# Weights of the second half of a decoder layer: two units of 128 rows loaded together, as rows of 8 KB

## Chip, cores and metric

The kernel runs on all 8 cores of one Trainium2 chip, in one launch, with no exchange between the cores. The metric is the device time of the slowest core, in microseconds (us); the time before is 215.57 us, the median of 3 runs (215.36 to 215.81).

## What is computed

One decoder layer on x of 512 tokens by 1024 columns, float32: an input projection feeds two attention branches (a latent one with rotary keys and a dilated one), each with a sigmoid gate of 1024 columns; the gated branches are merged, projected, normalised, and followed by a squared-ReLU MLP of width 4096.

```python
proj = x @ w_in
q_a, kv_a, k_r, qkv_d, gates = jnp.split(proj, SPLITS, axis=-1)
y_a = mla_attention(q_a, kv_a, k_r, g_q_a, w_uq, g_kv_a, w_ukv) @ w_o_mla
...
y_b = o_b.reshape(B, S, DIL_WIDTH) @ w_o_dil
g = jax.nn.sigmoid(gates.reshape(B, S, N_BRANCH, D) + b_gate)
mixed = (g[:, :, 0] * y_a + g[:, :, 1] * y_b) @ w_out
h = layer_norm(ALPHA * x + mixed, ln1_g, ln1_b)
f = jnp.square(jax.nn.relu(h @ w_ff1)) @ w_ff2
return layer_norm(ALPHA * h + f, ln2_g, ln2_b)
```

## The kernel before

Each core owns 64 of the 512 tokens and works out all of the layer for them; it computes keys and values for all tokens itself. So every core reads every weight once, 64 MB in all, and uses each for its 64 tokens.

The weights are cut into units. In the second half a unit is 128 rows of a matrix by 1024 columns: 16 units of the gates (`z`), 8 of the two output projections (`o`), 8 of the mixing projection (`out`), 32 of each MLP matrix (`ff1`, `ff2`). Such a unit costs the PE one call of `halves` (L900): two matmuls with 64 columns of stationary data, which fill the two halves of the 128 PSUM partitions, 512 columns each. The trace shows four records for one unit. Before these come the units of the values, keys and queries (`dv`, `kv`, `qa`, `dk`, `uq`, `dq`), and between the gates the two units `ukv`, whose four halves ScalarE and VectorE first split into a high and a low part (L469, L669).

`STEPS` lists by hand the order in which the steps run; `ORDER` adds the splits. Every engine walks this order and does its own part, with semaphores between them. `LOADS` is the list of loads, in the order in which the steps use them. All of them are issued by SP, one DMA per load (L398). 128 rows of 1024 float32 are 512 KB, one row of 4 KB per partition. A load goes to a slot: 24 slots of 4 KB per partition in `raw_loads`, and 21 more (`late_raw_loads_of_...`) where other tensors lay until they were done with. Load n + 45 or so takes the slot that came free n-th: `SLOT` and `BEFORE` (L168) are filled in the order in which units and splits end. Ahead of each load SP waits until the unit that used the slot last is done (`unit_done`, `w_low`, `pv_ps`); SP works strictly in order. A matmul waits for its own load alone (`landed`, L869).

`w_gate` and `w_ff1` are laid out on the host so that one unit is one contiguous block (`by_parts(..., 1)`); `w_o`, `w_out` and `w_ff2` are read from the matrices as they are, where 128 rows of 1024 columns are contiguous too.

At the end, the last unit of `ff2` is followed by the statistics of the rows (L795), three small matmuls, the normalisation, and the output.

```python
raw = sb("raw_loads", [P, NRAW, FB])
...
sp.dma_start(raw_place(u)[:, first:src.shape[1]], src[:, first:]).then_inc(raw_in[SLOT[n]], 16)
...
def landed(u):
    pe.wait_ge(raw_in[SLOT[LN[u]]], RAW_COUNT[u])
```

Of the kernel before, what the change touches and what calls it, by code (L numbers as in the profile page):

```python
# [36 lines left out]
PAIRS = HEADS // 2  # L37
# [5 lines left out]
C_DV, C_GATE = C_DQ + 2 * DW, C_DQ + 3 * DW  # L43
# [6 lines left out]
FB = 1024  # L50
NFB = DFF // FB
# [5 lines left out]
AT, _at = {}, 0  # L57
# [40 lines left out]
UNITS = [u for u in STEPS if u[0] in ("dv", "kv", "qa", "dk", "dq", "uq", "ukv", "z", "o", "out", "ff1", "ff2")]  # L98
UN = {u: n for n, u in enumerate(UNITS)}
# [8 lines left out]
NRING = 7  # L108
LAG = 1
AHEAD = NRING - LAG  # L110
NRAW, NLATE = 24, 21
LOADS, SPLITS = [], []
for _u in UNITS:
    if _u[0] == "dv":
        LOADS.append(("xdv", _u[1]))
        SPLITS.append(("x", _u[1]))
    elif _u[0] in ("kv", "dk"):
        if _u[1] % 2 == 0:
            LOADS.append((_u[0], _u[1] // 2))
    else:  # L120
        LOADS.append(_u)
    SPLITS += [i for i in ITEMS if i[:2] == _u]
LN = {u: n for n, u in enumerate(LOADS)}
SN = {u: n for n, u in enumerate(SPLITS)}
# [21 lines left out]
BY_PLACE = sorted(range(KD), key=place_of)  # L146


ORDER, _split = [], 0
# [14 lines left out]

AFTER_X, AFTER_RING, AFTER_VALUES, AFTER_LAST = range(0, 4), range(4, 13), range(13, 17), range(17, NLATE)
SLOT, BEFORE = list(range(NRAW)), [None] * NRAW  # L168
for _kind, _n in ORDER:
    _late = {("dk_end", 0): AFTER_X, ("latent", 2 * PAIRS - 1): AFTER_RING, ("pv", PAIRS - 1): AFTER_VALUES,  # L170
             ("pv", 2 * PAIRS - 1): AFTER_LAST}.get((_kind, _n), ())
    SLOT += [NRAW + _s for _s in _late]
    BEFORE += [None for _s in _late]
    if _kind == "split" and load_of(SPLITS[_n])[2]:
        SLOT.append(SLOT[LN[load_of(SPLITS[_n])[0]]])
        BEFORE.append(SPLITS[_n])
    elif _kind == "unit" and UNITS[_n] in LN and UNITS[_n][0] not in ("kv", "dk", "ukv"):
        SLOT.append(SLOT[LN[UNITS[_n]]])
        BEFORE.append(UNITS[_n])


def tokens_of(core):
# [39 lines left out]
def layer_kernel(nc, a, out):  # L222
    st, early, late_keys = ExitStack(), ExitStack(), ExitStack()
    with st:
        def sb(name, shape, dt=F32, stack=st):
            return stack.enter_context(nc.sbuf_tensor(name, shape, dt))

        def sem(name):
            return st.enter_context(nc.semaphore(name))


        raw = sb("raw_loads", [P, NRAW, FB])
        xo = sb("x_own", [P, KD, OWN])
        ot = sb("attention_out_t", [P, 2 * PAIRS, OWN])
        zraw = sb("projection_halves", [P, 2, FB])
# [75 lines left out]
        w_high, w_low, xo_set, unit_done = (sem(n) for n in ("w_high", "w_low", "xo_set", "unit_done"))  # L311
# [11 lines left out]
        pv_ps, o_set = sem("pv_ps"), sem("o_set")  # L323
# [7 lines left out]
        def load(u):  # L331

            kind, n = u
            packed = {"xdv": "xdv", "kv": "w_kv", "dk": "w_dk", "qa": "w_qa", "dq": "w_dq", "uq": "w_uq", "ukv": "w_ukv", "z": "w_gate", "ff1": "w_ff1"}
            if kind in packed:
                return a[packed[kind]][n]
            if kind == "o":
                return a[("w_o_dil", "w_o_mla")[n // PAIRS]][0][n % PAIRS * P:(n % PAIRS + 1) * P, :]
            k = BY_PLACE[n] if kind == "out" else n
            return a[{"out": "w_out", "ff2": "w_ff2"}[kind]][0][k * P:(k + 1) * P, :]  # L340

        def own_tile(buf, tile):

# [5 lines left out]
            RAW_COUNT[u] = _count[SLOT[n]]  # L349

        def raw_place(u):
            slot = SLOT[LN[u]]
            if slot < NRAW:
                return raw[:, slot, :]
            for places, buf in ((AFTER_X, late_x), (AFTER_RING, late_r), (AFTER_VALUES, late_v), (AFTER_LAST, late_k)):
                if slot - NRAW in places:
                    first = (slot - NRAW - places.start) * FB
                    return buf[:, first:first + FB]

        def parts(split):  # L360

            u, columns, _ = load_of(split)
            src = raw_place(u)[:, columns]
            if split[0] == "x":
                return src, xt[:, split[1], 0, :], xt[:, split[1], 1, :]
            slot, w = RN[split] % NRING, columns.stop - columns.start
            return src, ring[:, slot, 0, 0:w], ring[:, slot, 1, 0:w]
# [7 lines left out]
        @block.sync  # L375
        def _(sp):
            for n, u in enumerate(LOADS):
                if BEFORE[n] in SN:
                    sp.wait_ge(w_low, SN[BEFORE[n]] + 1)
                    if BEFORE[n][0] == "dv":  # L380
                        sp.wait_ge(xo_set, BEFORE[n][1] + 1)
                elif BEFORE[n] is not None:
                    sp.wait_ge(unit_done, UN[BEFORE[n]] + 1)
                elif SLOT[n] - NRAW in AFTER_X:
                    sp.wait_ge(unit_done, UN[("dk", KD - 1)] + 1)
                elif SLOT[n] - NRAW in AFTER_RING:
                    sp.wait_ge(unit_done, UN[("ukv", 1)] + 1)
                elif SLOT[n] - NRAW in AFTER_VALUES:
                    sp.wait_ge(pv_ps, PAIRS)
                elif SLOT[n] - NRAW in AFTER_LAST:  # L390
                    sp.wait_ge(pv_ps, 2 * PAIRS)
                src = load(u)
                first = 0
                if n == 0:

                    first = S
                    sp.dma_start(raw_place(u)[:, 0:S], src[:, 0:S]).then_inc(x0_in, 16)
                sp.dma_start(raw_place(u)[:, first:src.shape[1]], src[:, first:]).then_inc(raw_in[SLOT[n]], 16)  # L398
                if u == ("xdv", KD - 1):
                    sp.dma_start(cst[:, :], a["const"]).then_inc(cst_in, 16)  # L400
            for c in range(2):
                cs = slice(c * S // 2, (c + 1) * S // 2)
                sp.wait_ge(rows_set, 2 + c)
                sp.dma_start(out[:, cs], rows[0:OWN, 1, cs]).then_inc(out_done, 16)
            sp.wait_ge(out_done, 64)
# [455 lines left out]
        def _(pe):  # L861
# [4 lines left out]
                pe.wait_ge(w_low, SN[item] + 1)  # L866
                return RN[item] % NRING

            def landed(u):  # L869
                pe.wait_ge(raw_in[SLOT[LN[u]]], RAW_COUNT[u])  # L870

            def three(out_, stationary, moving, first, last):
# [27 lines left out]
            def halves(stationary, u, columns, acc, first, last):  # L900

                w = (columns.stop - columns.start) // 2
                for c in range(2):
                    at = columns.start + c * w
                    ins = nc.tensor.matmul(acc[c * OWN:(c + 1) * OWN, 0:w], stationary, raw_place(u)[:, at:at + w], start=first, stop=last)  # L905
                return ins

            def own_pair(i, u, w):

                landed(u)  # L910
                for n in range(2):
# [15 lines left out]
            def uq(m):  # L927
                if m == 0:
                    pe.wait_ge(qat_set, NQL)
                    pe.wait_ge(kvt_low, 2)  # L930
                landed(("uq", m))
                return halves(qat[:, m, :], ("uq", m), slice(0, 2 * QL), bank[6], m == 0, m == NQL - 1)

            def rows_1024(stationary, u, acc, first, last):

                landed(u)
                return halves(stationary, u, slice(0, FB), acc, first, last)
# [273 lines left out]
                    gain()  # L1211


WEIGHTS = ["w_o_mla", "w_o_dil", "w_out", "w_ff2"]


def by_parts(w, parts):

    return np.ascontiguousarray(w.reshape(-1, parts, P, w.shape[1]).transpose(0, 2, 1, 3).reshape(-1, P, parts * w.shape[1]))
# [43 lines left out]
```

## Time and profile before

| | |
|---|---|
| median of 3 runs | 215.57 us (215.36 to 215.81) |
| the profiled execution's own time | 216.06 us |
| its span, first to last instruction, slowest core (core 7) | 214.1 us |
| spans of the other cores | 211.7 to 213.2 us (core 1: 212.6) |
| PE busy | 189.5 us, 89% of the span |
| DVE, ACT, POOL busy | 59.9, 60.8, 17.3 us |
| bytes read by a core | 64.08 MB |
| SP's DMA queue | 92.6% of 16 engines' span |

The profile is that of the slowest core. In the slices of the span a digit is tenths of busy time. The DMA share is that of 16 DMA engines: 1.00 means that all 16 had a packet in work all the time (neighbouring packets of an engine overlap by a few ns, so that 1.01 can occur). A packet is one row of a DMA, and each DMA adds a packet of 4 bytes on each engine, which signals its end. The granted clock of the PE has two levels, 1.2 GHz (0.5) and 2.4 GHz (1.0).

### The profile page before, as it was taken

What the parts mean: (1) busy time and instruction counts of PE and PEld (TensorE: products, weight loads), DVE (VectorE), ACT (ScalarE), POOL (GpSimd) and SP (SyncE); (2) the same over time, 40 slices, a digit from 0 to 9 for tenths busy, and PEclk for the clock granted to TensorE, in tenths of its full rate; (3) what the DMA queues carried; (4) which work ended last, traced back from release to release, by engine and by line L of the source; (5) the groups of instructions that cost most, each with busy time, mean ns of one, the idle gap of its engine ahead of it and who ended that gap; (6) DMA issues with size and microseconds to landing.
All of it is one profiled execution on the core that took longest, in us unless ns stands there. A gap on an engine that the chain in (4) does not pass through costs nothing.

```text
span 214.1 us, 2709 instructions; the slowest of 8 cores (211.7 to 214.1 us)
## 1 busy us (share of the span) xinstructions
PE 189.5 (89%) x1065; PEld 105.1 (49%) x1065; DVE 59.9 (28%) x133; ACT 60.8 (28%) x131; POOL 17.3 (8%) x28
## 2 busy tenths in 40 slices
PE   3399999999999999999998897799999999767570
PEld 0289898899885684444353543233333533111120
DVE  0279806564622106253242303400000000000013
ACT  3167505673500277142329400211121110000000
POOL 0082100000900034000000000000000000000000
PEclk9999999999999999999999999699999999999976
DMA  4999999999999999999999999999999999999601
GB/s 94 253 327 332 306 321 342 318 313 328 332 340 328 323 326 308 323 323 334 342 311 336 330 322 317 314 324 315 342 342 325 341 334 322 302 320 354 223 15 49
DMA packets 18917, 64.51 MB, mean 301 GB/s; under 512 B 2261, under 2 KB 2647, under 8 KB 18906
## 3 DMA queue, kind: packets, MB, share of 16 engines
q1 hardware_dynamic: 18448, 64.12, 92.6%
q10 hardware_dynamic: 458, 0.23, 0.4%
q8 instruction: 8, 0.13, 0.2%
q14 instruction: 3, 0.02, 0.0%
HBM read 64.08 MB, written 0.26 MB: 301 GB/s over the span
## 4 chain that ended last, share of the span: by engine, by line
PE 76%; DMA 12%; ACT 5%; DVE 3%; issue 2%; DVEq 0%; SPq 0%; ACTq 0%
PE bank L905 39%; PE bank L874 25%; DMA raw_loads<-in_w_ff 9%; DMA raw_loads<-in_xdv 3%; PE bank L1091 2%; PE bank L1081 2%; PE bank L1105 1%; ACT kv_then_probabilities L552 1%; PE bank L1148 1%; PE bank L1174 1%; DVE bn_statistics L795 1%; PE bank L1073 1%; ACT L552 1%; PE bank L1127 1%; ACT gates_t L577 1%
## 5 line engine op out<-in xcount | busy, mean ns | idle before, releaser
L874 PE MATMUL bank<-weight_parts,x_t 128*128 128x288 f32 (+1 forms) x168 | 30.9, 346 | 3.9 <-DVE weight_parts L669 3.9
L874 PEld LDWEIGHTS bank<-weight_parts,x_t 128*128 128x128 f32 x168 | 27.2, 194 | 8.9 <-DVE weight_parts L669 5.5
L905 PE MATMUL bank<-raw_loads,hidden_t 128*64 128x512 f32 x72 | 19.3, 656 | 5.3 <-DMA raw_loads<-in_w_ff 5.3
L795 DVE BATCH_NORM_STATS2 bn_statistics<-bank 128x6 f32<-128x512 f32 x2 | 1.4, 698 | 78.0 <-PE bank L905 78.0
L669 DVE TENSOR_TENSOR weight_parts<-raw_loads,weight_parts 128x512 fp32r<-128x512 f32 (+1 forms) x28 | 18.0, 674 | 16.0 <-ACT weight_parts L469 16.0
L905 PE MATMUL bank<-raw_loads,x_own 128*64 128x512 f32 (+2 forms) x128 | 22.2, 480 | 0.0
L469 ACT ACTIVATE weight_parts<-raw_loads 128x512 fp32r<-128x512 f32 (+1 forms) x28 | 15.1, 570 | 17.4 <-PE bank L874 4.7
L874 PE MATMUL bank<-x_t,weight_parts 128*128 128x384 f32 x96 | 17.8, 340 | 0.0
L874 PEld LDWEIGHTS bank<-x_t,weight_parts 128*128 128x128 f32 x96 | 16.5, 188 | 0.9 <-issue 0.9
L905 PE MATMUL bank<-raw_loads,h_t 128*64 128x512 f32 x68 | 15.4, 595 | 0.0
L905 PEld LDWEIGHTS bank<-raw_loads,hidden_t 128*64 128x64 f32 x72 | 4.7, 143 | 19.6 <-DMA raw_loads<-in_w_ff 13.6
L589 ACT ACTIVATE deviation<-bank,deviation 128x1 f32<-128x1 f32 x2 | 0.5, 261 | 46.3 <-DVE deviation L802 46.3
L905 PEld LDWEIGHTS bank<-raw_loads,x_own 128*64 128x64 f32 x128 | 8.2, 136 | 7.9 <-issue 6.4
L437 POOL TENSOR_SCALAR q_a_then_bias<-distance,attention_constants 128x384 f32<-128x384 f32 x4 | 5.9, 1482 | 48.8 <-PE bank L1008 28.1
L905 PE MATMUL bank<-late_raw_loads_of_ring,h_t 128*64 128x512 f32 x32 | 8.5, 693 | 1.4 <-DVE h_t L812 1.4
L905 PE MATMUL bank<-late_raw_loads_of_ring,hidden_t 128*64 128x512 f32 x36 | 8.6, 601 | 1.4 <-DMA late_raw_loads_of_ring<-in_w_ff 1.2
L905 PEld LDWEIGHTS bank<-raw_loads,h_t 128*64 128x64 f32 x68 | 4.8, 137 | 8.8 <-issue 8.8
L606 ACT ACTIVATE projection_halves<-bank 128x512 f32<-128x512 f32 x4 | 2.4, 598 | 17.8 <-PE bank L905 17.8
L669 DVE TENSOR_TENSOR x_t<-raw_loads,x_t 128x512 fp32r<-128x512 f32 x8 | 5.6, 700 | 6.3 <-ACT x_t L469 6.2
L610 ACT ACTIVATE hidden_t<-bank 128x512 f32<-128x512 f32 x4 | 2.4, 597 | 15.0 <-PE bank L1174 15.0
L905 PE MATMUL bank<-raw_loads,mixed_t 128*64 128x512 f32 x28 | 6.6, 594 | 0.0
L469 ACT ACTIVATE x_t<-raw_loads 128x512 fp32r<-128x512 f32 x8 | 5.0, 631 | 4.1 <-DMA raw_loads<-in_xdv 4.1
(170 smaller groups left out, 205.5 us busy)
## 6 DMA issues: line engine op xcount, KB each, us to landing
raw_loads<-in_w_ff SPq DMA_DIRECT2D x35, 512.0 KB, 19.5
late_raw_loads_of_ring<-in_w_ff SPq DMA_DIRECT2D x17, 512.0 KB, 19.2
raw_loads<-in_w_gate SPq DMA_DIRECT2D x16, 512.0 KB, 19.0
raw_loads<-in_xdv SPq DMA_DIRECT2D x7, 512.0 KB, 11.8
raw_loads<-in_w_out SPq DMA_DIRECT2D x7, 512.0 KB, 20.1
raw_loads<-in_w_dk SPq DMA_DIRECT2D x4, 512.0 KB, 17.1
raw_loads<-in_w_dq SPq DMA_DIRECT2D x4, 512.0 KB, 18.2
raw_loads<-in_w_o_dil SPq DMA_DIRECT2D x4, 512.0 KB, 19.8
```

What stands on the lines that cost most here:

```text
L437: nc.gpsimd.tensor_scalar(bias[:, j % 2, :], distance[:, 0:DKEYS], const("slope")[:, j:j + 1], None, ALU.mult).then_inc(pchain, 1)
L469: nc.scalar.activation(high, src, copy).then_inc(w_high, 1)
L552: nc.scalar.activation(prob[:, n, 0:w], src, ACT.Exp, bias=nm[:, n:n + 1], scale=factor, accum_out=rs[:, n:n + 1]).then_inc(exp_set, 1)
L577: nc.scalar.activation(zt[:, e, :], zt[:, e, :], ACT.Sigmoid).then_inc(gate_set, 1)
L606: nc.scalar.activation(zraw[:, b % 2, 0:S], bank[6 + b % 2][:, :], ACT.Relu).then_inc(f_read, 1)
L610: nc.scalar.activation(ff[:, b * FT:(b + 1) * FT, :].rearrange("p k n -> p (k n)"), bank[5 - b % 2][:, :], ACT.Square).then_inc(f_set, 1)
L669: nc.vector.tensor_tensor(dst, src, high.bitcast(F32), ALU.subtract).then_inc(signal, 1)
L795: link(nc.vector.bn_stats(bns[:, n, :], bank[2][:, :]))
L874: ins = nc.tensor.matmul(out_, stationary(s), moving(m), start=first and n == 0, stop=last and n == 2)
L905: ins = nc.tensor.matmul(acc[c * OWN:(c + 1) * OWN, 0:w], stationary, raw_place(u)[:, at:at + w], start=first, stop=last)
L1081: ins = nc.tensor.matmul(bank[n][to:to + 64, 0:w], q[head, 2 * in_half + half_of, :], k[head, j, :], start=g < PAIRS, stop=True)
L1091: ins = nc.tensor.transpose(bank[2 + g % 2][:, t * P:(t + 1) * P], prob[:, g % 2, t * P:(t + 1) * P], ident[:, :])
```

## The change

The loads of `z`, `o`, `out`, `ff1` and `ff2` bring two units each. On the host all these matrices are laid out in blocks of 128 rows of 8 KB, a row of the one unit beside the row of the other (`by_parts(..., 2)`), and a load goes to two slots side by side, 8 KB per partition. `load_at` tells which load brings a unit, and at which column. Only the last two units of `ff2` stay single loads of 512 KB (kind `last`), read out of the two halves of their block. The slots are now 24 and 20; a table (`FREE_AT`, `FREED_BY`) gives each load the slot, or the even pair of slots, that comes free first in the order of the steps, and SP waits for both former users. The buffer `raw_loads` has the same size; a late buffer loses one slot. The 96 units of these kinds took 96 loads and take 49. The steps of the compute engines and their order are the same.

```diff
-NRAW, NLATE = 24, 21
+NRAW, NLATE, NSINGLE = 24, 20, 2
+PAIRED = ("z", "o", "out", "ff1", "ff2")
+def load_at(unit):
+    kind, n = unit
+    if kind == "ff2" and n >= KF - NSINGLE:
+        return ("last", n - (KF - NSINGLE)), 0
+    return ((kind, n // 2), n % 2 * FB) if kind in PAIRED else (unit, 0)
...
-    else:
-        LOADS.append(_u)
+    elif load_at(_u)[0] not in LOADS:
+        LOADS.append(load_at(_u)[0])
...
+SIZE = [2 if u[0] in PAIRED else 1 for u in LOADS]
+SLOT, BEFORE = [], []
+for _n, _u in enumerate(LOADS):
+    _s = min(range(0, NRAW + NLATE, SIZE[_n]), key=lambda s: (max(FREE_AT[s:s + SIZE[_n]]), s))
+    _all = range(_s, _s + SIZE[_n])
+    SLOT.append(_s)
+    BEFORE.append([FREED_BY[s] for s in _all])
+    for s in _all:
+        FREE_AT[s], FREED_BY[s] = DONE_AT[_u]
...
-        raw = sb("raw_loads", [P, NRAW, FB])
+        raw = sb("raw_loads", [P, NRAW * FB])
...
+            if kind == "last":
+                return a["w_ff2"][(KF - NSINGLE + n) // 2][:, n % 2 * FB:(n % 2 + 1) * FB]
+            packed = {"xdv": "xdv", "z": "w_gate"}
+            return a[packed.get(kind, "w_" + kind)][n]
...
-                if BEFORE[n] in SN:
-                    sp.wait_ge(w_low, SN[BEFORE[n]] + 1)
...
+                for freed_by, slot in zip(BEFORE[n], range(SLOT[n], SLOT[n] + SIZE[n])):
+                    if freed_by in SN:
+                        sp.wait_ge(w_low, SN[freed_by] + 1)
...
-            def landed(u):
+            def landed(unit):
+                u = load_at(unit)[0]
                 pe.wait_ge(raw_in[SLOT[LN[u]]], RAW_COUNT[u])
...
+                brought, offset = load_at(u)
                 for c in range(2):
-                    at = columns.start + c * w
-                    ins = nc.tensor.matmul(acc[c * OWN:(c + 1) * OWN, 0:w], stationary, raw_place(u)[:, at:at + w], start=first, stop=last)
+                    at = offset + columns.start + c * w
+                    ins = nc.tensor.matmul(acc[c * OWN:(c + 1) * OWN, 0:w], stationary, raw_place(brought)[:, at:at + w], start=first, stop=last)
...
-    shared["w_gate"] = np.concatenate([by_parts(w_in[:, C_GATE + b * D:C_GATE + (b + 1) * D], 1) for b in range(2)])
+    shared["w_gate"] = np.concatenate([by_parts(w_in[:, C_GATE + b * D:C_GATE + (b + 1) * D], 2) for b in range(2)])
+    shared["w_o"] = np.concatenate([by_parts(np.asarray(inputs[name])[0], 2) for name in ("w_o_dil", "w_o_mla")])
+    shared["w_out"] = by_parts(np.asarray(inputs["w_out"])[0].reshape(KD, P, D)[BY_PLACE].reshape(D, D), 2)
+    shared["w_ff2"] = by_parts(np.asarray(inputs["w_ff2"])[0], 2)
```

The queue of SP between the first gates and the first output projection, before:

```order
L398 DMA raw_loads<-in_w_gate 128x1024 [waits xo_set,w_low] x2
L398 DMA raw_loads<-in_w_gate 128x1024 [waits w_low]
L398 DMA raw_loads<-in_w_ukv 128x1024 [waits xo_set,w_low] x2
L398 DMA raw_loads<-in_w_gate 128x1024 [waits w_low]
L398 DMA raw_loads<-in_w_gate 128x1024 [waits xo_set,w_low] x2
L398 DMA raw_loads<-in_w_gate 128x1024 [waits w_low] x4
L398 DMA raw_loads<-in_w_gate 128x1024 [waits unit_done] x4
L398 DMA raw_loads<-in_w_gate 128x1024 [waits w_low] x2
L398 DMA raw_loads<-in_w_o_dil 128x1024 [waits w_low]
```

and now:

```order
L413 DMA raw_loads<-in_w_gate 128x2048 [waits xo_set,w_low]
L413 DMA raw_loads<-in_w_gate 128x2048 [waits w_low,xo_set]
L413 DMA raw_loads<-in_w_ukv 128x1024 [waits xo_set,w_low] x2
L413 DMA raw_loads<-in_w_gate 128x2048 [waits xo_set,w_low]
L413 DMA raw_loads<-in_w_gate 128x2048 [waits w_low]
L413 DMA raw_loads<-in_w_gate 128x2048 [waits unit_done] x2
L413 DMA raw_loads<-in_w_gate 128x2048 [waits xo_set,w_low]
L413 DMA raw_loads<-in_w_gate 128x2048 [waits unit_done,w_low]
L413 DMA raw_loads<-in_w_o 128x2048 [waits unit_done]
```

Four gate units now go ahead of `ukv` where three did, and the seventh gate load (`z.12`, `z.13`) waits for the last split of `ukv.1`.

The end of the same queue, before:

```order
L398 DMA late_raw_loads_of_x<-in_w_ff 128x1024 [waits unit_done]
L398 DMA raw_loads<-in_w_ff 128x1024 [waits unit_done] x7
L398 DMA late_raw_loads_of_ring<-in_w_ff 128x1024 [waits unit_done] x9
L398 DMA raw_loads<-in_w_ff 128x1024 [waits unit_done] x11
L404 DMA out_y<-rows 64x256 [waits rows_set] x2
```

and now:

```order
L413 DMA raw_loads<-in_w_ff 128x2048 [waits unit_done] x4
L413 DMA late_raw_loads_of_ring<-in_w_ff 128x2048 [waits unit_done] x4
L413 DMA raw_loads<-in_w_ff 128x2048 [waits unit_done] x6
L413 DMA late_raw_loads_of_values<-in_w_ff 128x1024 [waits unit_done] x2
L419 DMA out_y<-rows 64x256 [waits rows_set] x2
```

The last 28 loads of one unit are now 14 loads of two, and the two that close the queue still bring one unit each.

## Rows read from the trace of the kernel before

**Rows 1.** The page: DMA share in 40 slices, SP's queue (q1).
```profile
DMA  4999999999999999999999999999999999999601
...
q1 hardware_dynamic: 18448, 64.12, 92.6%
```
**Rows 2.** The page's DMA issues: KB each, median us from issue to landing.
```profile
raw_loads<-in_w_gate SPq DMA_DIRECT2D x16, 512.0 KB, 19.0
```
**Rows 3.** Stretches of core 7: busy us (instructions), then clock, DMA share, GB/s.
```profile
160.00:180.00 20.00, 20.00 (x106) 8.01 (x104) 0.00 (x0) 1.79 (x3) 0.00 (x0) 1.00 1.00 335
...
200.00:205.00 5.00, 3.44 (x12) 0.82 (x12) 0.00 (x0) 0.00 (x0) 0.00 (x0) 0.80 0.34 138
```
**Rows 4.** The stretch 160 to 180 us on cores 0, 1, 2 and 3.
```profile
core 0: us, PE busy (x) PEld busy (x) DVE busy (x) ACT busy (x) POOL busy (x), PEclk, DMA share, GB/s
...
160.00:180.00 20.00, 20.00 (x106) 8.02 (x104) 0.00 (x0) 1.79 (x3) 0.00 (x0) 1.00 1.00 337
...
core 1: us, PE busy (x) PEld busy (x) DVE busy (x) ACT busy (x) POOL busy (x), PEclk, DMA share, GB/s
...
160.00:180.00 20.00, 20.00 (x108) 8.01 (x106) 0.00 (x0) 2.39 (x4) 0.00 (x0) 1.00 1.01 338
...
core 2: us, PE busy (x) PEld busy (x) DVE busy (x) ACT busy (x) POOL busy (x), PEclk, DMA share, GB/s
...
160.00:180.00 20.00, 20.00 (x106) 8.01 (x104) 0.00 (x0) 1.79 (x3) 0.00 (x0) 1.00 1.00 320
...
core 3: us, PE busy (x) PEld busy (x) DVE busy (x) ACT busy (x) POOL busy (x), PEclk, DMA share, GB/s
...
160.00:180.00 20.00, 20.00 (x106) 8.02 (x104) 0.00 (x0) 2.39 (x4) 0.00 (x0) 1.00 1.00 319
```
**Rows 5.** DMA view, core 7, from 20 to 40 us, then from 60 to 200.
```profile
DMA packets 2107, 6.46 MB, mean 323 GB/s; under 512 B 233, under 2 KB 233, under 8 KB 2106
...
q1 hardware_dynamic: 2106, 6.45, 98.7%
...
DMA packets 12538, 45.71 MB, mean 326 GB/s; under 512 B 1397, under 2 KB 1399, under 8 KB 12531
...
q1 hardware_dynamic: 12523, 45.59, 100.1%
```
**Rows 6.** DMA view, core 7, stretches of 1 ns with one packet: 4 KB, 8 KB, completion.
```profile
q1 hardware_dynamic: 1, 0.00, 993.8%
...
q14 instruction: 1, 0.01, 1931.2%
...
q1 hardware_dynamic: 1, 0.00, 56.2%
```
**Rows 7.** Timeline of PE on core 1 at the end: start, us, records, wait.
```profile
181.67 7.89 PE L905 MATMUL bank<-late_raw_loads_of_ring,hidden_t 128*64 128x512 f32 x36
189.39 1.03 PE L905 MATMUL bank<-raw_loads,hidden_t 128*64 128x512 f32 x4
...
204.63 1.08 PE L905 MATMUL bank<-raw_loads,hidden_t 128*64 128x512 f32 x4 [0.22 <-DMA raw_loads<-in_w_ff]
```
**Rows 8.** Timeline of PE on core 7 at the end.
```profile
201.35 1.08 PE L905 MATMUL bank<-raw_loads,hidden_t 128*64 128x512 f32 x4 [1.50 <-DMA raw_loads<-in_w_ff]
202.63 4.49 PE L905 MATMUL bank<-raw_loads,hidden_t 128*64 128x512 f32 x12 [0.21 <-DMA raw_loads<-in_w_ff]
```
**Rows 9.** Timelines of ACT, DVE, PE and SP, core 7, around the splits of ukv.
```profile
53.54 1.16 ACT L469 ACTIVATE weight_parts<-raw_loads 128x512 fp32r<-128x512 f32 x2 [3.47 <-DMA raw_loads<-in_w_ukv]
54.60 0.70 ACT L514 ACTIVATE q_a_t<-bank,columns 128x64 f32<-128x64 f32 x3
...
54.20 3.62 DVE L669 TENSOR_TENSOR weight_parts<-raw_loads,weight_parts 128x512 fp32r<-128x512 f32 x4 [3.16 <-ACT weight_parts L469]
...
57.30 2.16 PE L905 MATMUL bank<-raw_loads,q_a_t 128*64 128x384 f32 x12
...
38.37 19.38 SPq L398 DMA_DIRECT2D raw_loads<-in_w_gate  x13
```

More of the change, by code:

```diff
@@ L163 @@
         _split_to(RN[_step] + AHEAD)
[L167 to L173, printed above, removed]
-    if _kind == "split" and load_of(SPLITS[_n])[2]:
[L175 to L179, printed above, removed]
+AFTER_X, AFTER_RING, AFTER_VALUES, AFTER_LAST = range(24, 28), range(28, 36), range(36, 40), range(40, 44)
+LATE = {("dk_end", 0): AFTER_X, ("latent", 2 * PAIRS - 1): AFTER_RING, ("pv", PAIRS - 1): AFTER_VALUES, ("pv", 2 * PAIRS - 1): AFTER_LAST}
+FREE_AT, FREED_BY = [-1] * NRAW + [None] * NLATE, [None] * (NRAW + NLATE)
+DONE_AT = {}
+for _at, (_kind, _n) in enumerate(ORDER):
+    for _s in LATE.get((_kind, _n), ()):
+        FREE_AT[_s] = _at
+    if _kind == "split" and load_of(SPLITS[_n])[2]:
+        DONE_AT[load_of(SPLITS[_n])[0]] = _at, SPLITS[_n]
+    elif _kind == "unit" and load_at(UNITS[_n])[0] in LN and UNITS[_n][0] not in ("kv", "dk", "ukv"):
+        DONE_AT[load_at(UNITS[_n])[0]] = _at, UNITS[_n]
+SIZE = [2 if u[0] in PAIRED else 1 for u in LOADS]
[7 more added lines that the diff above has]
+        FREE_AT[s], FREED_BY[s] = DONE_AT[_u]
 def tokens_of(core):
@@ L333, in load @@
             kind, n = u
[L334 to L340, printed above, removed]
+            if kind == "last":
+                return a["w_ff2"][(KF - NSINGLE + n) // 2][:, n % 2 * FB:(n % 2 + 1) * FB]
+            packed = {"xdv": "xdv", "z": "w_gate"}
+            return a[packed.get(kind, "w_" + kind)][n]
         def own_tile(buf, tile):
@@ L351, in raw_place @@
         def raw_place(u):
[L352 to L358, printed above, removed]
+            slot, width = SLOT[LN[u]], SIZE[LN[u]] * FB
+            for places, buf in ((range(NRAW), raw), (AFTER_X, late_x), (AFTER_RING, late_r), (AFTER_VALUES, late_v), (AFTER_LAST, late_k)):
+                if slot in places:
+                    first = (slot - places.start) * FB
+                    return buf[:, first:first + width]
         def parts(split):
@@ L377, in _ @@
             for n, u in enumerate(LOADS):
-                if BEFORE[n] in SN:
-                    sp.wait_ge(w_low, SN[BEFORE[n]] + 1)
[L380 to L391, printed above, removed]
+                for freed_by, slot in zip(BEFORE[n], range(SLOT[n], SLOT[n] + SIZE[n])):
+                    if freed_by in SN:
+                        sp.wait_ge(w_low, SN[freed_by] + 1)
+                        if freed_by[0] == "dv":
+                            sp.wait_ge(xo_set, freed_by[1] + 1)
+                    elif freed_by is not None:
+                        sp.wait_ge(unit_done, UN[freed_by] + 1)
+                    elif slot in AFTER_X:
+                        sp.wait_ge(unit_done, UN[("dk", KD - 1)] + 1)
+                    elif slot in AFTER_RING:
+                        sp.wait_ge(unit_done, UN[("ukv", 1)] + 1)
+                    elif slot in AFTER_VALUES:
+                        sp.wait_ge(pv_ps, PAIRS)
+                    elif slot in AFTER_LAST:
+                        sp.wait_ge(pv_ps, 2 * PAIRS)
                 src = load(u)
@@ L1211, in _ @@
                     gain()
-WEIGHTS = ["w_o_mla", "w_o_dil", "w_out", "w_ff2"]
 def by_parts(w, parts):
@@ L1226 @@
     x = np.asarray(inputs["x"])[0]
-    shared = {name: np.ascontiguousarray(inputs[name]) for name in WEIGHTS}
+    shared = {}
     w_in = np.asarray(inputs["w_in"])[0]
@@ L1232 @@
     w_dv = by_parts(w_in[:, C_DV:C_GATE], 1)
-    shared["w_gate"] = np.concatenate([by_parts(w_in[:, C_GATE + b * D:C_GATE + (b + 1) * D], 1) for b in range(2)])
+    shared["w_gate"] = np.concatenate([by_parts(w_in[:, C_GATE + b * D:C_GATE + (b + 1) * D], 2) for b in range(2)])
+    shared["w_o"] = np.concatenate([by_parts(np.asarray(inputs[name])[0], 2) for name in ("w_o_dil", "w_o_mla")])
+    shared["w_out"] = by_parts(np.asarray(inputs["w_out"])[0].reshape(KD, P, D)[BY_PLACE].reshape(D, D), 2)
+    shared["w_ff2"] = by_parts(np.asarray(inputs["w_ff2"])[0], 2)
     w_ff1 = np.asarray(inputs["w_ff1"])[0]
-    shared["w_ff1"] = np.concatenate([by_parts(w_ff1[:, b * FB:(b + 1) * FB], 1) for b in range(NFB)])
+    shared["w_ff1"] = np.concatenate([by_parts(w_ff1[:, b * FB:(b + 1) * FB], 2) for b in range(NFB)])
     w_ukv = np.asarray(inputs["w_ukv"]).reshape(KVL, HEADS, NOPE + VD)
```

## The prediction, made before the change was run

> **What bounds the kernel now.** I read the DMA side first. In the slices of the page [rows 1] the DMA digits are 9 from the second slice (5.4 us) to the 37th, which ends at 198 us: the 16 engines always have a packet in work. Loads land 19.0 us after their issue [rows 2], while at 325 GB/s a load of 512 KB (0.524 MB) takes 1.61 us, so some 12 loads lie in the queue at any time. A queue that is never dry and engines that never rest: the loads set the pace, if somebody waits for them at the end. The timelines of PE show that [rows 7, 8]. On core 1 PE works without a gap until 189.39 us, 9 units (36 records) in 7.89 us, 0.877 us each; from then on it waits before every unit for a DMA of `w_ff`, one unit each 1.6 us, to the last one at 204.63. What comes after the last unit (statistics, normalisation, output; core 7's span ends 7.0 us after its last unit) is not touched. So the time is: the start, 64 MB through the DMA engines, one unit of PE, and that tail.
>
> **What a packet costs.** From 60 to 200 us all data are rows of 4 KB; 45.59 MB in 12,523 packets less 1,397 completions is 4.10 KB a row, and 140 us x 16 engines x 1.001 / 11,126 rows is 201 ns a row [rows 5]. A packet of 4 KB that nothing disturbs takes 159 ns: the stretch of 1 ns with one packet reads 993.8% of 16 engines, 9.938 x 16 [rows 6]. The last packets on core 7, when most engines are done, come to the same: 138 GB/s at a share of 0.34 is 406 GB/s at full share, 161 ns a row [rows 3]. So of 201 ns some 42 are waiting. For what? From 160 to 180 us cores 0 and 1 move 337 and 338 GB/s, cores 2 and 3 move 320 and 319 [rows 4], all with every engine busy and with the same instructions. Neighbours agree within 1 GB/s and the pairs differ by 18, so a good part of the waiting is for something that two cores share.
>
> **The change, part by part.**
> *Rows.* 94 of the 96 units come as rows of 8 KB: 47 loads of 128 rows, 8 rows on each of the 16 engines, 376 rows where 752 were. The trace holds a packet of 8 KB, an instruction fetch: 1931.2% of 16 engines for 1 ns, 309 ns [rows 6]. Two rows of 4 KB take 318, so 9 ns go per pair: 376 x 9 = 3.4 us per engine.
> *Completions.* 47 loads fewer are 47 packets of 9 ns fewer on each engine (56.2% [rows 6]): 0.4 us.
> Together 3.8 us, if the engines alone set the rate. That is one end. At the other end the shared limit gives it all back as waiting: 0 us. Longer rows could also hurt at that limit; no row shows it, so I leave 0.5% of the 152 us (49.3 MB at 325 GB/s) for it, 0.8 us, an estimate. The row nearest to the question is the stretch from 20 to 40 us, where the rows are shorter: 6.45 MB in 2,106 less 233 packets, 3.44 KB a row, 323 GB/s at 98.7% busy [rows 5]. Per byte, 4.10 KB against 3.44 gains 0.9% in rate, which would be 10 ns a row, but nothing per busy engine (168.6 ns a row of 3.44 KB and 201.4 of 4.10 are both 0.049 ns per byte). The two readings lie at the two ends; I take the middle, **-1.9 us**.
> The Trainium skill ("HBM Reference", Specifications) says that two cores share one memory stack and get some 358 GB/s each. The trace agrees that pairs go together, at 319 to 338 [rows 4]. By that page, as an estimate, at most another 10% of rate is to be had from better rows, 14 us of the 152, and nothing where the stack is already the limit.
> *Slots and SP's queue.* A pair needs two slots, and SP waits for both in order. Most loads wait for units 44 slots back, 71 us of loading (44 x 1.61), and PE is never that far behind, since it ends up waiting for the loads. The tightest place is the seventh gate load (`z.12`, `z.13`), which now waits for the last split of `ukv.1`: DVE ends that at 54.20 + 3.62 = 57.8 us [rows 9]. Before, 13 gate loads were issued in 19.38 us from 38.37 on [rows 9], `z.12` tenth, about 51.8. So its issue comes 6 us later out of a lead of 19.0 [rows 2]; the queue holds 13 us of work then and does not run dry. Price 0. Were the cover gone, each us without loads would cost 1 us.
> *ukv lands later.* Four gate units lie ahead of it in place of three, 1.6 us. ACT already waits 3.47 us for it, to 53.54, and behind that wait stand the copies of `q_a_t`, done at 55.3; PE uses them at 57.30 [rows 9]. With 1.6 us more they are done at 56.9, still ahead of it. If not, PE has slack at the end: it waits for DMA before each unit there. Price 0.
> *The landing of pairs.* Until PE begins to wait (189.39 us on core 1 [rows 7]) units lie ready before their use, alone or in pairs. At the end PE gets two units every 3.2 us in place of one every 1.6. The last pair (`ff2.28`, `ff2.29`) is complete when unit 29 was, at 202.6 on core 7; units 30 and 31 follow 1.28 us apart (201.35, 202.63 [rows 8]), the last at 205.1. At full clock four units from 202.6 on need 3 x 0.877 + 1.08 = 3.7 us, to 206.3; before, the last unit alone ended at 205.1 + 1.08 = 206.2. Price **+0.1 us**; without the two single loads it would be a unit more.
> *Sum.* -1.9 + 0.1 = -1.8 us on the profiled execution's 216.06 us. Its slowest core fell to the lower clock at the end (0.80 from 200 to 205 us [rows 3]), which the median of the runs, 0.49 us lower, need not contain. So 215.57 - 1.8 = **213.8 us**, its own range 212.0 to 214.9.
>
> **Rivals.**
> *No change.* The limit is the one that two cores share, and shorter packets only wait longer: 215.57 + 0.1 = 215.7 us. For it: the pairs of cores [rows 4], and the equal time per byte of 3.44 and 4.10 KB rows. Against it: of the 201 ns of a row 159 are the engine's own, and that part shrinks. If the DMA cuts rows of 8 KB in two, only the completions go, which is the same case; the 8 KB packet [rows 6] speaks against it. The Trainium skill ("DMA: Bandwidth & Descriptors", SWDGE vs HWDGE vs iDMA) wants packets of at most 4096 B; by that the longer row brings nothing, and the 309 ns are the only row here that speaks of it. Chance 0.18.
> *Far more.* The 42 ns of waiting come once per row, whatever its length. Then an engine saves 376 x (42 + 9) = 19 us, and PE becomes the bound. From 189.39 us core 1 has 11 units left (its waits lie 1.5 us apart to 204.63 [rows 7]); without waits they need 11 x 0.877 = 9.6 us and end at 199.2, where they now end at 205.7, 6.5 earlier. Span 212.6 - 6.5 = 206.1, 8.0 under the slowest: 207.6 us. Against it: rows of 3.44 KB would then have been 3 to 4% slower per byte than those of 4.10, and they are not [rows 5]. Chance 0.12.
> *Slower, by PE's clock.* In the end PE works 1.96 us (0.877 + 1.08) and rests 1.2, twice as long a rest as now. On core 7 the clock already falls in this stretch: granted 0.80 from 200 to 205, and its last three units take 4.49 us in place of 2.8 [rows 3, 8]. If the clock falls to 1.2 GHz on one core ahead of the last four units, each takes 1.75 us, and they end at 202.63 + 7.0 = 209.6, 2.5 later than the 207.1 of the profiled run: 218.0 us without a gain in rate, 216.2 with the forecast's. It decides from a gain under 2.5 us on. For it: one core in eight shows it, and the slowest core counts. Against it: seven do not. With the case in which long rows move worse, chance 0.22.
>
> **How the numbers follow.** Forecast 0.48, no change 0.18, far more 0.12, slower 0.22. A measurement of this kernel can tell 0.2% (0.43 us) from no change. Faster by more than that hold the forecast and "far more", 0.60; within it 0.18; slower 0.22. The range must reach from the nearer half of "far more" to the clock's case with the forecast's gain: 210.0 to 216.6, which leaves out the rest of those two cases, some 0.18.
>
> **What would show it.** Right: SP's queue has 8 KB packets and some 6,800 packets fewer (47 x (128 + 16) = 6,768), still a share near 1.00 to 200 us, and 328 to 331 GB/s from 60 to 200 us in place of 326; PE begins to wait for DMA near where it did and the last unit starts some 2 us earlier. No change: 326 GB/s with fewer packets. Far more: over 340 GB/s, and PE without waits to the last unit. Slower: a granted clock under 1.0 from 195 us on, and last units of 1.75 us. A DMA share under 0.95 between 60 and 80 us would show that the slots run out, which I price at nothing.

## The result, and the profile after

| | before | after |
|---|---|---|
| median of the runs, us | 215.69 (215.36 to 216.34, 4 runs) | 212.88 (212.00 to 213.80, 4 runs) |
| profiled execution, us | 216.06 | 213.80 |
| its slowest core's span, us | 214.1 | 211.8 |
| packets on SP's queue (that core) | 18,448 | 11,680 |

The ratio is 0.9859, with a 95% interval from 0.9833 to 0.9885: faster by 1.4%, some 3.0 us (2.8 by the two medians). Two later measurements of the same kernel gave 0.9825 [0.9794, 0.9856] and 0.9839 [0.9808, 0.9871]. All ratios, here and below, are taken among executions in the usual state, while the medians hold also the few in which a die or a core ran slower, so that a ratio need not be the quotient of two medians.

The page after, DMA share in 40 slices, the packets of the core, and SP's queue:

```profile
DMA  5899999999999999999999999999999999999401
...
DMA packets 12149, 64.50 MB, mean 305 GB/s; under 512 B 1509, under 2 KB 1895, under 8 KB 6122
...
q1 hardware_dynamic: 11680, 64.12, 91.6%
```

The same 64.12 MB went in 11,680 packets, 6,768 fewer than in [rows 1], to the packet the number predicted. The digits still stay at 9 until the 37th slice, which ends at 196 us.

The DMA view from 60 to 180 us, where all loads of the changed kind flow, core 2 of the kernel after:

```profile
DMA packets 5537, 40.30 MB, mean 336 GB/s; under 512 B 621, under 2 KB 623, under 8 KB 625
...
q1 hardware_dynamic: 5522, 40.18, 99.5%
```

and the same stretch on core 7 of the kernel before:

```profile
DMA packets 10779, 39.31 MB, mean 328 GB/s; under 512 B 1200, under 2 KB 1202, under 8 KB 10772
...
q1 hardware_dynamic: 10764, 39.20, 100.0%
```

The packets under 512 B are completions; the rest of the queue's packets are rows. After: 5,522 less 621 rows, 120 us x 16 engines x 0.995 / 4,901 = 389.8 ns each. Before: 1,920 us x 1.000 / 9,564 = 200.8 ns, 401.6 for two. On these two cores a pair of rows became 11.8 ns cheaper at the same full share; 376 pairs make 4.4 us. They are not quite typical. Over the eight cores the rate from 60 to 180 us is 325 to 329 GB/s before and 334 to 336 after, and the packets of all cores from 80 to 180 us took 199.6 ns in the mean before and 389.8 after (389.3 and 388.1 in the two later profiles). That is 9 to 11 ns a pair, or 3.5 to 4.2 us.

PE's timeline at the end, core 1 after, which answers to [rows 7]:

```profile
185.29 5.32 PE L922 MATMUL bank<-raw_loads,hidden_t 128*64 128x512 f32 x24
190.88 1.94 PE L922 MATMUL bank<-raw_loads,hidden_t 128*64 128x512 f32 x8 [0.27 <-DMA raw_loads<-in_w_ff]
194.41 1.94 PE L922 MATMUL bank<-raw_loads,hidden_t 128*64 128x512 f32 x8 [1.60 <-DMA raw_loads<-in_w_ff]
196.87 1.94 PE L922 MATMUL bank<-raw_loads,hidden_t 128*64 128x512 f32 x8 [0.52 <-DMA raw_loads<-in_w_ff]
198.63 1.89 PE L922 MATMUL bank<-late_raw_loads_of_values,hidden_t 128*64 128x512 f32 x8
```

The first wait of the same core before was this:

```profile
190.68 1.08 PE L905 MATMUL bank<-raw_loads,hidden_t 128*64 128x512 f32 x4 [0.27 <-DMA raw_loads<-in_w_ff]
```

PE begins to wait where it did (at 190.6 us, before at 190.4) and then takes two units (8 records) at a time; the last two need no wait of their own. Loading is still what ends last. On the median core the last load has landed at 201.4 us, against 204.7 before; in two more profiled executions of the same kernel at 200.8 and 201.05. So the loads end 3.3 to 3.9 us earlier.

The windows 160 to 180 and 200 to 205 us of core 2, the slowest after (columns as in [rows 3]):

```profile
160.00:180.00 20.00, 20.00 (x106) 8.01 (x104) 0.00 (x0) 2.39 (x4) 0.00 (x0) 1.00 1.00 342
200.00:205.00 5.00, 4.89 (x16) 1.26 (x12) 0.06 (x1) 0.00 (x0) 0.00 (x0) 0.68 0.02 8
```

and its PE timeline there:

```profile
195.68 1.94 PE L922 MATMUL bank<-raw_loads,hidden_t 128*64 128x512 f32 x8 [0.43 <-DMA raw_loads<-in_w_ff]
199.54 3.43 PE L922 MATMUL bank<-raw_loads,hidden_t 128*64 128x512 f32 x8 [1.92 <-DMA raw_loads<-in_w_ff]
202.75 2.14 PE L922 MATMUL bank<-late_raw_loads_of_values,hidden_t 128*64 128x512 f32 x8
```

On this core the granted clock fell to the lower level after a rest of 1.92 us (the mean from 200 to 205 us is 0.68): its last pair took 3.43 us where 1.94 is usual, the last two units 2.14 where core 1 took 1.89. That is 1.7 us, and it makes core 2 the slowest: 211.8 us, where the next is 210.6. A rest of 1.60 us on core 1 was followed by no fall.

### The profile page after: what moved, and what is told of

It reads as the page before. It is cut to its first block, busy times and chain, and to the rows that moved or that the text cites. A ratio compares the mean times of both kernels' runs of the same rounds, so it can differ in the third digit from the quotient of the medians.

```text
span 211.8 us, 2705 instructions; the slowest of 8 cores (207.5 to 211.8 us)
## 1 busy us (share of the span) xinstructions
PE 189.9 (90%) x1065; PEld 107.7 (51%) x1065; DVE 59.9 (28%) x133; ACT 61.2 (29%) x131; POOL 17.5 (8%) x28
## 3 DMA queue, kind: packets, MB, share of 16 engines
q1 hardware_dynamic: 11680, 64.12, 91.6%
## 4 chain that ended last, share of the span: by engine, by line
PE 68%; DMA 20%; ACT 5%; DVE 3%; issue 2%; DVEq 0%; SPq 0%; ACTq 0%
PE bank L922 31%; PE bank L890 26%; DMA raw_loads<-in_w_ff 16%; DMA raw_loads<-in_xdv 3%; PE bank L1108 2%; PE bank L1098 2%; PE bank L1122 1%; ACT kv_then_probabilities L567 1%; DVE bn_statistics L810 1%; PE bank L1165 1%; PE bank L1090 1%; ACT L567 1%; PE bank L1191 1%; PE bank L1144 1%; ACT gates_t L592 1%
## 5 line engine op out<-in xcount | busy, mean ns | idle before, releaser
L890 PE MATMUL bank<-weight_parts,x_t 128*128 128x288 f32 (+1 forms) x168 | 32.2, 356 | 4.8 <-DVE weight_parts L684 4.8
L890 PEld LDWEIGHTS bank<-weight_parts,x_t 128*128 128x128 f32 x168 | 28.4, 202 | 10.0 <-DVE weight_parts L684 6.4
L922 PE MATMUL bank<-raw_loads,hidden_t 128*64 128x512 f32 x80 | 20.3, 637 | 3.3 <-DMA raw_loads<-in_w_ff 3.3
L484 ACT ACTIVATE weight_parts<-raw_loads 128x512 fp32r<-128x512 f32 (+1 forms) x28 | 15.6, 572 | 18.1 <-PE bank L890 10.0
L890 PEld LDWEIGHTS bank<-x_t,weight_parts 128*128 128x128 f32 x96 | 16.5, 188 | 0.9 <-issue 0.9
L922 PE MATMUL bank<-raw_loads,h_t 128*64 128x512 f32 x64 | 14.3, 594 | 0.0
L922 PEld LDWEIGHTS bank<-raw_loads,hidden_t 128*64 128x64 f32 x80 | 5.9, 141 | 15.4 <-issue 11.3
L922 PE MATMUL bank<-late_raw_loads_of_ring,h_t 128*64 128x512 f32 x24 | 7.3, 772 | 1.4 <-DVE h_t L827 1.4
L922 PE MATMUL bank<-late_raw_loads_of_ring,hidden_t 128*64 128x512 f32 x32 | 7.0, 592 | 0.0
L890 PE MATMUL bank<-kv_t,weight_parts 128*128 128x512 f32 x24 | 6.0, 400 | 0.0
(172 smaller groups left out, 209.5 us busy)
```

The costliest lines, as they stand in the source:

```text
L484: nc.scalar.activation(high, src, copy).then_inc(w_high, 1)
L890: ins = nc.tensor.matmul(out_, stationary(s), moving(m), start=first and n == 0, stop=last and n == 2)
```

## The experiments

Four theories stood against each other. **Rows**: each row costs an engine some 9 ns beside its bytes, so what counts is the number of rows. **Loads**: the number of DMAs and completions counts. **Place**: what counts is that more adjacent memory is read at a time, however it is cut. **Shared limit**: what an engine saves comes back as waiting. Every kernel but one computes what the changed kernel does; the one that adds work says so. The diffs are against the changed kernel and show the lines that matter; "..." marks what is left out.

**The change again.**

> The changed kernel once more, for comparison on the same chip. All theories: 212.9 us, ratio 0.986 to the kernel before, 331 to 340 GB/s from 60 to 180 us.

Measured: 212.29 us, 0.9825 [0.9794, 0.9856]. The gain repeats, and is rather larger.

**The same 49 loads, rows of 4 KB** (rows_4k). The two halves of a row go to slots that are not neighbours; the memory that a load reads is the same block.

```diff
...
+                if SIZE[n] == 2:
+                    sp.dma_start(pair_place(u), src.rearrange("p (h f) -> p h f", h=2)).then_inc(raw_in[SLOT[n]], 16)
+                    continue
...
```

> The changed kernel with its blocks in memory, its 49 loads and its order of slots; only the two halves of an 8 KB row go to places that are not side by side, so each load is 256 rows of 4 KB. Theory rows (what a packet costs beside its bytes, once per row): the gain goes, 215.6 us, 326 GB/s from 60 to 180 us. Theory loads (fewer loads and completions, more bytes in the queue): the gain stays, 212.9 us. Theory place (longer contiguous stretches of memory per engine): the gain stays, 212.9 us.

Measured: 216.24 us, 1.0021 [0.9996, 1.0047]. The whole gain is gone. Its DMA view from 60 to 180 us, core 6:

```profile
DMA packets 10127, 39.10 MB, mean 326 GB/s; under 512 B 600, under 2 KB 602, under 8 KB 10120
...
q1 hardware_dynamic: 10112, 38.98, 99.2%
```

The completions are the changed kernel's (600 against 621), the rows are those of before: 1,920 us x 0.992 / 9,512 = 200.2 ns each. Loads and place kept, the row halved, and no gain: both theories fall.

**Two DMAs per pair, partitions 0 to 63 and 64 to 127** (half_loads), meant to double the number of loads at rows of 8 KB.

```diff
...
+                if SIZE[n] == 2:
+                    for c in range(2):
+                        rows_of = slice(c * P // 2, (c + 1) * P // 2)
+                        sp.dma_start(raw_place(u)[rows_of, :], src[rows_of, :]).then_inc(raw_in[SLOT[n]], 16)
+                    continue
```

> The changed kernel with each load of two units issued as two DMAs of 64 partitions, 512 KB each, in rows of 8 KB: as many DMAs and completions as before the change. Theory rows: 213.2 us (47 completions of 9 ns more, 0.4). Theory loads: 215.7 us, the gain goes. Theory place: 212.9 us.

Measured: 280.25 us, executions from 267.86 to 287.95, too far apart for a ratio; none of the theories expected this. The DMA view from 60 to 180 us, core 3:

```profile
DMA packets 4235, 27.73 MB, mean 231 GB/s; under 512 B 847, under 2 KB 849, under 8 KB 863
...
q1 hardware_dynamic: 4221, 27.63, 101.6%
```

This is the slowest core. The engines count as busy throughout, and a row of 8 KB takes 1,920 x 1.016 / 3,374 = 578 ns in place of 389.8. The other cores move 258 to 325 GB/s in the same stretch, and on core 7 the rate rises within it, from 217 GB/s in its first 3 us to 339 from 80 to 180 us, as fast as with whole pairs. The kernel says nothing on the number of loads, since something else slows its rows; the next one is for that.

**Two DMAs per pair, even and odd partitions** (even_odd). The same numbers of DMAs, rows and completions as half_loads.

```diff
...
+                if SIZE[n] == 2:
+                    for c in range(2):
+                        sp.dma_start(raw_place(u)[c::2, :], src[c::2, :]).then_inc(raw_in[SLOT[n]], 16)
+                    continue
```

> Each load of two units as two DMAs of 64 rows of 8 KB, partitions 0, 2, 4 and so on in the one and 1, 3, 5 in the other, where the kernel with half loads had 0 to 63 and 64 to 127. If loads of 512 KB with 8 KB rows were slow there because neighbouring partitions share a way into memory, which 64 adjacent ones leave half unused: packets of 8 KB mostly at 309 ns again and some 213 to 214 us. If any DMA of 64 partitions is slow: 260 to 290 us as there, packets at 430 to 590 ns.

Measured: 213.21 us, 0.9869 [0.9818, 0.9921]. The DMA view from 60 to 180 us, core 3:

```profile
DMA packets 6125, 40.15 MB, mean 335 GB/s; under 512 B 1227, under 2 KB 1229, under 8 KB 1231
...
q1 hardware_dynamic: 6110, 40.04, 99.4%
```

As many completions as before the change (1,227 against 1,200), and the gain stays: 1,920 x 0.994 / 4,883 = 390.8 ns a row. These are two executions only. In the trace more than half of the packets of 8 KB take 309 ns or less, as that theory wanted; their mean is as in the changed kernel. The loads theory falls a second time, and the slowness of half_loads lies in which rows one DMA takes, not in how many DMAs there are.

**Rows of 2 KB** (rows_2k), cut by 256 B of padding after each 512 columns in memory, in the same 49 loads.

```diff
...
+                    sp.dma_start(raw_place(u).rearrange("p (h f) -> p h f", h=PIECES), src.rearrange("p (h f) -> p h f", h=PIECES)[:, :, 0:2 * FB // PIECES]).then_inc(raw_in[SLOT[n]], 16)
...
```

> The changed kernel with the blocks in memory padded by 256 bytes after every 512 columns, so that each load of two units is 512 rows of 2 KB. Theory rows (a price per row, whatever its length): against rows of 4 KB 752 rows more per engine, at 9 to 11 ns 6.8 to 8.3 us: ratio to the kernel before 1.032 to 1.039, 222.5 to 224.5 us, and some 311 to 315 GB/s from 60 to 180 us. Theory shared limit (the waiting makes up for the rows' own price): within 1 us of rows of 4 KB, 216 us, 324 GB/s or more.

Measured: 224.60 us, 1.041 [1.039, 1.043]. The DMA view from 80 to 180 us, core 7:

```profile
DMA packets 15580, 31.01 MB, mean 310 GB/s; under 512 B 477, under 2 KB 479, under 8 KB 15574
...
q1 hardware_dynamic: 15566, 30.91, 101.5%
```

100 us x 16 engines are 1,600 us, and 1,600 x 1.015 / 15,089 rows = 107.6 ns. The bytes per busy engine fall as the rows get shorter; a shared limit alone would have hidden that.

**Rows of 16 KB** (rows_16k): four units per load, the last four singly.

```diff
-NRAW, NLATE, NSINGLE = 24, 20, 2
+NRAW, NLATE, NSINGLE, GROUP = 24, 20, 4, 4
...
-    return ((kind, n // 2), n % 2 * FB) if kind in PAIRED else (unit, 0)
+    return ((kind, n // GROUP), n % GROUP * FB) if kind in PAIRED else (unit, 0)
...
```

> Four units per load, rows of 16 KB, the last four units singly. Theory rows: 188 rows fewer per engine at 9 to 14 ns, 1.7 to 2.6 us, and 24 completions fewer, 0.2 us: 210.1 to 211.0 us if the queue never runs dry; the third load of the gates now waits for the last split of ukv (57.8 us) with about 1.4 us in hand, which could cost 1 to 2 us of it. Theory shared limit (waiting takes back what rows save): 212.9 us. Theory loads: 211.5 us (the step from 49 to 27 loads is half of that from 96 to 49).

Measured: 215.18 us, 0.9964 [0.9929, 0.9999]. The DMA view from 80 to 180 us, core 4:

```profile
DMA packets 2324, 33.75 MB, mean 338 GB/s; under 512 B 260, under 2 KB 262, under 8 KB 264
...
q1 hardware_dynamic: 2310, 33.65, 99.5%
```

and its window from 60 to 65 us (columns as in [rows 3]):

```profile
60.00:65.00 5.00, 5.00 (x30) 4.48 (x30) 1.56 (x8) 0.49 (x1) 0.00 (x0) 1.00 0.59 200
```

and what SP's queue waited for (us in all, times, the longest):

```profile
SPq L414 <- DVE weight_parts L685: 19.1, 4, 16.5
```

In the steady stretch the rows do a little better: 1,600 x 0.995 / 2,050 = 776.6 ns for 16 KB, where two rows of 8 KB take 779.6. But a load of four needs four slots at once. One waits 16.5 us for the last splits of `ukv`, the queue runs dry, and the share falls to 0.59, where with pairs it is at least 1.00 on every core in the same 5 us. This is the stall that the prediction had looked for in pairs and priced at nothing; with fours it is there.

**Pairs for the gates, fours from the output projections on** (z8k_rest16k), to take that stall away.

```diff
...
+    g = 2 if kind == "z" else GROUP
+    return ((kind, n // g), n % g * FB) if kind in PAIRED else (unit, 0)
...
```

> Gates in pairs as in the change, all later weights four units to a load in rows of 16 KB, the last four units singly. No load now waits late for the splits of ukv, so the hole in the queue of the kernel with rows of 16 KB throughout (DMA share 0.59 from 60 to 65 us) should be gone. If that hole was its loss: 211.0 to 212.0 us (0.75% more rate than rows of 8 KB over 110 us is 0.8 us, 20 completions are 0.2). If rows of 16 KB themselves are no better or worse: 212.3 to 213.5 us.

Measured: 213.80 us, 0.9885 [0.9860, 0.9909]: no better than the change. PE's timeline at the end, core 4:

```profile
187.83 3.65 PE L924 MATMUL bank<-raw_loads,hidden_t 128*64 128x512 f32 x16 [1.06 <-DMA raw_loads<-in_w_ff]
194.26 5.06 PE L924 MATMUL bank<-raw_loads,hidden_t 128*64 128x512 f32 x16 [2.77 <-DMA raw_loads<-in_w_ff]
199.14 3.61 PE L924 MATMUL bank<-late_raw_loads_of_values,hidden_t 128*64 128x512 f32 x16
```

After a rest of 2.77 us four units (16 records) take 5.06 us where 3.65 is usual: the granted clock falls on four cores (0, 1, 4 and 7) between 193 and 204 us. From the last landing to the end of the last unit it is 2.2 to 3.8 us on those four cores, and 1.1 to 1.6 on the others. This execution took 217.24 us, 3.4 more than the median, so it shows how long loads at the end can lose time; that the median loses it so is not shown.

**Fours in the middle alone** (mixed_16k): pairs for the gates, fours up to `ff2.15`, pairs to the end, the last two singly.

```diff
...
+    if kind == "ff2" and n >= FOURS:
+        return ("late", (n - FOURS) // 2), n % 2 * FB
+    g = 2 if kind == "z" else 4
+    return ((kind, n // g), n % g * FB) if kind in PAIRED else (unit, 0)
...
```

> Gates in pairs, then four units to a load (rows of 16 KB) up to the sixteenth unit of ff2, then pairs, and the last two units singly: the end of the change with the middle of the kernel with rows of 16 KB. Theory rows: 102 rows of 16 KB fewer per engine than pairs have, at the 3 to 9 ns that the step from 8 to 16 KB showed or would have by its own price: 0.3 to 0.9 us under the change, ratio 0.980 to 0.985, if the end was what the kernel with four single units lost. If long rows cost something else: 213.5 us, as there.

Measured: 212.92 us, 0.9840 [0.9797, 0.9883], the same as the change beside it on that chip (0.9839). From 80 to 180 us its cores move 331 to 337 GB/s, the change's 335 and 336. What 8 KB rows leave to be had from longer ones is too little to measure here.

**No single loads at the end** (no_single).

```diff
-NRAW, NLATE, NSINGLE = 24, 20, 2
+NRAW, NLATE, NSINGLE = 24, 20, 0
```

> The changed kernel with the last two units in one load of 8 KB rows as well. Mechanism of the end: after the last landing two units of PE in place of one, 0.9 us later, and nothing else: 213.2 us where the change gives 212.3. If the single loads do nothing: 212.3 us.

Measured: 213.64 us, 0.9907 [0.9879, 0.9935]. PE's timeline at the end, core 1:

```profile
200.12 1.94 PE L922 MATMUL bank<-raw_loads,hidden_t 128*64 128x512 f32 x8 [0.67 <-DMA raw_loads<-in_w_ff]
202.63 1.94 PE L922 MATMUL bank<-late_raw_loads_of_values,hidden_t 128*64 128x512 f32 x8 [0.57 <-DMA late_raw_loads_of_values<-in_w_ff]
```

The last wait now has two units behind it. From the last landing to the end of the last unit it takes some 2.0 us, against 1.2 in the changed kernel. The 0.8 us are the unit that the prediction named.

**Extra matmuls in PE's rests at the end** (warm_end). It adds two matmuls of 512 columns, whose result nobody reads, after the units 21, 23, 25 and 27 of `ff2`, to fill part of the rests after one of which the clock of core 2 fell.

```diff
+            def warm():
+                for c in range(2):
+                    nc.tensor.matmul(bank[6][c * OWN:(c + 1) * OWN, :], own_tile(ht, 0), mixt[:, :], start=True, stop=True)
...
+                if kind == "ff2" and i in (21, 23, 25, 27):
+                    warm()
```

> The changed kernel with two more matmuls (of data at hand, into a bank that nobody reads) after each of the units 21, 23, 25 and 27 of ff2, while PE waits for the next pair; the output stays. If a fall of PE's clock in that stretch is part of the time of the slowest core: no core shows the lower clock between 190 us and its last unit, and the median falls by 0.3 to 0.8 us against the change (a core in which it fell ended 1.7 us later than the median of the cores). If the fall has another cause: the same time as the change, 212.3 us, and it falls as often.

Measured: 212.81 us, 0.9871 [0.9850, 0.9892]. No core falls before its last unit, and the median is that of the change (212.88, 212.29, 212.48). So the fall, where it comes, is not what the median consists of. (The expectation puts the core that fell 1.7 us behind the median core. It ended 2.3 behind, 211.8 against 209.5; 0.6 of that is its loads, which landed at 202.0.)

**The change a third time**, beside mixed_16k and even_odd.

> The changed kernel for comparison on this chip: ratio 0.983 to 0.986 to the kernel before.

Measured: 212.48 us, 0.9839 [0.9808, 0.9871]; no core falls before its last unit here either.

## Why the prediction was right, point by point

**What bounds the kernel** held: the loads set the pace before and after, and the end moved with their landing.

**Rows: the mechanism was right, the size was halved for nothing.** The term that failed is "I take the middle, -1.9 us". The upper end, 3.8 us, came about in full: the loads land 3.3 to 3.9 us earlier. That the measured 212.88 us still lies in the prediction's own range, 212.0 to 214.9, says little, since the text does not work that range out. The reason to halve it was that the limit which two cores share might give the saving back as waiting. The rows of four lengths show that it does not:

| row | undisturbed, ns | mean under load, ns | difference | kernel |
|---|---|---|---|---|
| 2 KB | 84 | 107.6 | 24 | rows_2k |
| 4 KB | 159 | 200.8 | 42 | before |
| 8 KB | 309 | 389.8 | 81 | after |
| 16 KB | 611 | 776.6 | 166 | rows_16k |

The column "undisturbed" is the share in a stretch of 1 ns in which a single packet begins, times 16, as in [rows 6]. The stretches lie in the middle of the load, with the other engines busy, so it is not the time on an idle chip; it is the commonest length of a packet there. For 8 KB it is now a row of the weights themselves; the three stretches are of the kernels after, rows_16k and rows_2k:

```profile
q1 hardware_dynamic: 1, 0.01, 1931.2%
```

```profile
q1 hardware_dynamic: 1, 0.02, 3818.8%
```

```profile
q1 hardware_dynamic: 1, 0.00, 525.0%
```

Two rows of half the length cost 9, 9 and 7 ns more than one (2 x 84 - 159, 2 x 159 - 309, 2 x 309 - 611): a price of the row. A completion of 4 bytes takes the same 9 ns [rows 6], and 9 ns and 75 for each 2 KB give all four lengths within 2 ns. What comes on top under load about doubles with the length, some 10 ns per KB: 2 x 24 against 42, 2 x 42 against 81, 2 x 81 against 166. The waiting goes with the bytes; the price per row is a saving that stays, though with the means under load it shrinks as rows get longer (14, 12 and 3 ns on these cores).

The packets of all eight cores from 80 to 180 us show how the waiting comes about. It is not spread over all packets. Of the packets of 2, 4 and 8 KB, 8, 17 and 31% take more than 20 ns over the column "undisturbed", and these take some 260 ns more than it in the mean; the rest stay within 20 ns of it. So there is one long packet for each 24 to 26 KB that an engine moves, whether that is 12 rows, 6 or 3 (with 16 KB rows one for each 30 KB, longer by 310 ns). A stretch of 2 ns on core 7 before, from 100.067 us, holds a long one of 4 KB, 13.00 x 16 x 2 = 416 ns:

```profile
q1 hardware_dynamic: 1, 0.00, 1300.0%
```

The comparison that the prediction leaned on, rows of 3.44 against 4.10 KB in [rows 5], was across two stretches with different loads in them, and at 9 ns a row they would differ by under 1% per byte, too little to read there. The other ground for the shared limit, pairs of cores 18 GB/s apart in [rows 4], was one stretch of 20 us: from 60 to 180 us cores 0 and 1 move 328 and 327 GB/s, cores 2 and 3 326 and 325. What makes the long packets, and whether the neighbour core does, is not shown: one core of a pair was never run alone.

**Completions** were put at 0.4 us. The runs don't show it: rows_4k saved as many and came out at 1.0021. Even_odd, which has as many as before, stands at 390.8 ns a row against 389.8, which over 120 us is 0.3 us, near the expected size, but from one core of one profile each, and the changed kernel's cores differ by more among themselves.

**"No change"** falls with the rate (336 against 328 GB/s, where 328 to 331 had been named as the sign of the forecast) and with rows_4k. The Trainium skill ("DMA: Bandwidth & Descriptors", SWDGE vs HWDGE vs iDMA) says that a packet has preferably at most 4096 B, in a table on transfers that GpSimd builds. The loads here are issued by SP, and for them the runs show no such preference: rows of 8 KB are moved in one packet each, at 389.8 ns, less than the 401.6 of two of 4 KB. **"Far more"** wanted over 340 GB/s in the mean and PE without waits; neither came, since the 42 ns were not once per row.

**Slots** were priced at nothing, and the window that was to show it agrees, core 2 from 60 to 80 us:

```profile
60.00:80.00 20.00, 20.00 (x120) 13.47 (x117) 4.21 (x13) 4.02 (x8) 3.26 (x3) 1.00 0.99 343
```

The share is 0.99. Rows_16k, with its 0.59, shows that the place was the right one to look at.

**ukv**: ACT's timeline on core 2 after, which answers to [rows 9]:

```profile
54.75 1.15 ACT L484 ACTIVATE weight_parts<-raw_loads 128x512 fp32r<-128x512 f32 x2 [2.62 <-DMA raw_loads<-in_w_ukv]
55.81 0.70 ACT L529 ACTIVATE q_a_t<-bank,columns 128x64 f32<-128x64 f32 x3
```

It comes 1.2 us later (54.75 against 53.54; 1.6 was expected), the copies of `q_a_t` end at 56.5 (56.9 expected), and PE, which uses `q_a_t` on this core from 59.36 us on, does not wait for them. Price 0, as said.

**The landing of pairs**: from the last landing to the end of the last unit it is 1.2 us on the median core, where it was 1.1 before. The +0.1 us holds, and no_single shows what the two single loads save.

**The clock** was the rival on the other side, with a price of 2.5 us and one core in eight. It came on one core of one of three profiled executions, for 1.7 us, after just such a rest. It took part of the gain of that execution (without it the slowest core would have been core 6, 1.2 us earlier), and could not turn the sign because the gain in rate was about twice the forecast's. In the profiled execution of even_odd, 214.05 us, it came on three cores (3, 4 and 7) before their last unit. How often it falls in executions without a profile stays open; since the extra matmuls did not move the median, it does not seem to count there.

**The sum with the upper end in place of the middle**: -3.8 + 0.1 = -3.7 us on 215.57 gives 211.9, or 0.983, which the intervals of the two later measurements hold and that of the first misses by less than 0.001. One of the first's four executions, the profiled one, had the fall of the clock. The forecast, 213.8 us or 0.992, lies outside all three intervals: the way and the order of the time were right, the gain was put too small.

## What to carry to other kernels

Where the DMA engines are busy without a gap and PE ends up waiting for loads, count the rows: here each costs its bytes and some 9 ns of its own, so a layout that doubles 4 KB rows gives 2 to 3% of the loading time, one that doubles 8 KB rows under 1%. Longer rows are paid for in slots that must come free together, in longer rests of PE and in work behind the last landing, so group in the middle and keep the end in small pieces. The number of DMAs made no measurable difference here, where by the prediction's estimate some 12 units always lay in the queue.

## What the runs showed that was not expected

With DMAs whose rows are 64 neighbours (half_loads) the slowest core moves 231 GB/s and takes 578 ns per row of 8 KB; with the same number of rows, but every second one (even_odd), it is 335 GB/s and 390.8 ns. Both count as fully busy, so the loss is inside the packets: nearly all of them are longer (98% of those of 8 KB by over 20 ns, against 31% in the changed kernel). How much is lost differs from core to core, 231 to 339 GB/s from 80 to 180 us, and why is open. Whether the neighbouring partitions or the neighbouring memory cause it is not told apart, since a half changes both. Whoever splits a load in two should split by every second row, or measure it.
